# Moving the sixth part of the modulation product from the prompt attention into the sample attention

## The chip, the core and the metric

The kernel runs on one core of a Trainium2 chip. The metric is the device time of one execution in microseconds. TensorE is called PE here (PEld for its weight loads), VectorE DVE, ScalarE ACT, GpSimd POOL and SyncE SP. SP and POOL issue the transfers that matter here, each into a queue of its own.

## The reference

One decoder step for a prompt of 256 tokens and 8 sample sequences of one token each that share all weights. Cut to what the change touches:

```python
def _layer(x, c, pos, mixer, w_ada, b_ada, norm1_g, w_in, ..., norm2_g, w_gate, w_up, w_down):
    mod = jnp.einsum('bd,de->be', jax.nn.silu(c), w_ada) + b_ada      # w_ada (2048, 6*2048)
    shift1, scale1, gate1, shift2, scale2, gate2 = jnp.split(mod[:, None, :], 6, axis=-1)
    h = _rmsnorm(x, norm1_g) * (1 + scale1) + shift1
    q_nsa, kv_nsa, g_nsa, q_dil, kv_dil, g_merge = _project(h, w_in, pos)
    o_nsa, o_dil, states = mixer(q_nsa, kv_nsa, g_nsa, q_dil, kv_dil)
    ...
    x = x + gate1 * mix
    h = _rmsnorm(x, norm2_g) * (1 + scale2) + shift2
    f = jax.nn.silu(jnp.einsum('btd,df->btf', h, w_gate)) * jnp.einsum('btd,df->btf', h, w_up)
    x = x + gate2 * jnp.einsum('btf,fd->btd', f, w_down)

def _mixer_sample(q_nsa, kv_nsa, g_nsa, q_dil, kv_dil, *, cache_sel, cache_win, cache_dil1, ...):
    o_cmp, p_cmp = _cmp_attend(q_nsa, kvc, pos)           # compressed keys
    idx = _select_blocks(p_cmp, pos, ns)                  # 16 blocks of 64 keys by rank
    o_sel = _sel_attend(q_nsa, kvg, idx, pos)             # the selected blocks
    o_win, _ = _shared_attend(q_nsa, kvw[:, :, 0], kvw[:, :, 1], wmask)   # the last 512 keys
    o_nsa = _nsa_combine(g_nsa, o_cmp, o_sel, o_win)
    o_dil = _dilated_mix(q_dil, seqs, ...)                # three dilated windows
```

The modulation product has six parts of 2048 columns. The sixth is gate2, which is used only at the end of the layer.

## The kernel before

The program runs stage by stage, and each engine carries out its own list in order: norm and projection (to 522 us of the span), prompt attention (522 to 663.5), sample attention (663.5 to 754 and its tail to 773.5), then merge, output projection and feed-forward (to the end).

**The modulation product** is cut into 48 steps, eight for each part. A step loads 256 rows of `w_ada` by 2048 columns, 2 MB, into one of four 2 MB slots (`ada_load`, L561) and runs eight products of 512 columns on PE (`ada`, L778, L788; the profile counts 16). After a part's eighth step ACT copies the sums out (`ada_out`), PE turns them by four transposes (`ada_turn`, L793), and DVE adds the bias (`ada_mod`, L1825). Two parts are computed in the first norm, one in the projection, and the last three, 24 steps, in the prompt attention. Step `a` of these takes slot `(a - NA2 + 3) % 4`, so its load waits until step `a - 4` is done.

**The prompt attention** is a loop of 24 units (`UNITS`): eight dilated ones (head by half of the queries), then 16 of the other kind. In turn u PE makes the scores of unit u (L934 or L939), one step of the modulation product if `UNIT_OF_STEP` places one there, the transposes of the probabilities of unit u-1 (L947), and the products with the values of unit u-2 (L959 to L968). DVE masks and scales (L2092 to L2119), ACT takes the exponentials and empties the banks. Between the units DVE also runs the selection of blocks for the samples (`select`, L1984), which needs two tables that SP loads at L604 and L605 behind the load of step `NA2 + 13`. The first page of selected keys is gathered by POOL as soon as the sample queries are made; the next ones as slots come free.

**The sample attention** loops over the eight samples: `turn_keys` (L1041) transposes five blocks of keys, four of them from the sample's page and the fifth from the local window; `key_scores` (L1056) multiplies them with the queries. On every second sample `pair_probs` (L1073) transposes the probabilities of the pair before, and `pair_values` (L1087) multiplies them with the values of its pages and windows. ACT and DVE copy the transposed keys out in turn, from two banks. A page is 2 MB, gathered by POOL (`selected_gathers`, L698) into one of five slots: four of the modulation slots and one of its own; page w waits until page w-5 is used. The local rows of a sample are one load of 512 KB (L617) into one of three buffers. Then come 24 steps of dilated keys and scores (`dil_keys`, `dil_scores`) on rows that SP loads into the same five slots as they come free (`dil_load`, L606, six loads of 256 KB for a slot), the stage's tail, and the merge, whose first weights SP loads (L626) as soon as the dilated keys have freed their slot.

The placing of the steps in the units, and what ends the loop, are the lines

```python
    UNIT_OF_STEP = {NA2 + i: i if i < 2 else i - 1 for i in range(NF)}   # L533
        pe.wait_ge(*dve_.at("mod", ADA_PARTS - 1))                       # before the samples
```

Of the kernel before, what the change touches and what calls it, by code (L numbers as in the profile page):

```python
# [183 lines left out]
def program(nc, i_, o_, ctx, seen):  # L184
# [147 lines left out]
    win = [at(a, 1024).rearrange("p (t f) -> p t f", t=4) for a in win_at]  # L332
    SW = 656
    S = [at(z_qk.take(SW), SW), at(z_const.take(SW), SW)]
    PTW = 4 * P + P + 2 * P
    PTs = [at(z_const.take(PTW), PTW) for n in range(2)]
    Sw = at(z_at.take(256), 256).rearrange("p (c u r h) -> p c u r h", c=4, u=2, r=2)
    oR = at(z_at.take(2048), 2048).rearrange("p (c u r f) -> p c u r f", c=4, u=2, r=2)
    st_e = at(z_const.take(P), P)
# [4 lines left out]
    USES = 16  # L344

    def g_slot(w):

        return (slot3, ring0, ring0 + SLOT, ring0 + 2 * SLOT, xT0)[w % 5]
# [35 lines left out]
    NA1, NA2 = ADA_FIRST * ADA_STEPS, ADA_LAST * ADA_STEPS  # L384
# [6 lines left out]
    def ada_slot(a):  # L391

        return (a + 2) % 3 if a < NA1 else 3 if a < NA2 else (a - NA2 + 3) % 4
# [5 lines left out]
    def ada_banks(part_):  # L399

        return (bank[3], bank[1]) if part_ < ADA_FIRST else (bank[1], bank[1]) if part_ < ADA_LAST else (bank[6], bank[7])
# [28 lines left out]
    rows_of_tiles = {ADA_FIRST: mem[:, tmV0 + 1024:tmV0 + 1536]}  # L430
# [40 lines left out]
    win_in = [signal(f"window{s}_in") for s in range(3)]  # L471
# [60 lines left out]
    NF = NA - NA2  # L532
    UNIT_OF_STEP = {NA2 + i: i if i < 2 else i - 1 for i in range(NF)}  # L533
    PART_END = {UNIT_OF_STEP[(p + 1) * ADA_STEPS - 1]: p for p in range(ADA_LAST, ADA_PARTS)}
    TURN_AT = {10: ADA_LAST, 21: ADA_LAST + 1, NU + 1: ADA_LAST + 2}
    assert NF == 3 * ADA_STEPS and max(PART_END) == NU - 2

# [15 lines left out]
    def _(sp):  # L553
# [44 lines left out]
        for a in range(NA2 + 4, NA):  # L598
# [7 lines left out]
        def dil_load(w):  # L606

            kv, q = (w - 8) // 4, w % 4
            sp.wait_ge(*pe_.at("used", w - 5))
            for b in (2 * q, 2 * q + 1):  # L610
                for g, (_, d) in enumerate(DIL):
                    src = i_[f"cache_dil{g + 1}_kv"][0, b].rearrange("(n r) s h d -> n r s (h d)", r=d)[:, 0, kv]
                    sp.dma_start(dil_rows(kv, b, g), src)\
                        .then_inc(*slot_in[w % 5].mark(*(("use", w) if (b % 2, g) == (1, NG - 1) else ()), by=16))
# [1830 lines left out]
```

## Time and profile before

| | us |
|---|---|
| median of three runs | 1940.17 (1936.37 to 1943.34) |
| the profiled execution, its own time | 1936.3 |
| span of its trace | 1934.5 |
| prompt attention (523 to 663.5) | 140.5 |
| loop over the samples (663.5 to 726) | 62.5 |
| dilated part of the samples (726 to 753.6) | 27.6 |
| tail to the first product of the merge (753.6 to 773.5) | 19.9 |

The span leaves out 1.8 us of the execution. Since all stages follow one another on PE, a stage that becomes longer or shorter moves everything behind it.

The rows are read as follows. A row of the timeline gives start, length, engine, line, operation, tiles, shape and count, and in square brackets how long the engine was idle before and what ended that. A row of the stretches gives for each engine the busy time and the number of instructions, then the granted share of PE's full clock (2.4 GHz; 0.5 would be the lower level of 1.2 GHz throughout), the share of time in which the 16 DMA engines were busy, and what they moved in GB/s. A row of the issues gives tensor, queue, count, size of one, and the median time from issue to landing.

### The profile page before, as it was taken

To read this page: it belongs to the slowest core of one execution; us is meant where nothing else is said; L and a number is where in the kernel's file an instruction comes from. 1 tells how busy PE (TensorE), PEld (TensorE's weight loads), DVE (VectorE), ACT (ScalarE), POOL (GpSimd) and SP (SyncE) were. 2 spreads that over 40 slices of the span, in tenths; PEclk is the share of its full clock that TensorE was granted. 3 is DMA by queue.
4 is the path that set the end of the run, shared out by engine and by line. 5 is a ranking of instruction groups with operands and counts; after the bars stand their busy time and mean duration, and the time that the engine had idled before them with its cause. 6 is when DMAs were issued, how large, how long until landed. Compare 5 with 4: busy or idle time off the path is not lost.

```text
span 1934.5 us, 35692 instructions
## 1 busy us (share of the span) xinstructions
PE 1850.6 (96%) x15365; PEld 1697.5 (88%) x15365; DVE 976.1 (50%) x1622; ACT 749.9 (39%) x1101; POOL 58.3 (3%) x108
## 2 busy tenths in 40 slices
PE   7988999999998889999999989999999999999997
PEld 4556999999954556999999989999999999999996
DVE  3337466654366623644447674444444444745454
ACT  3437333344344533533334353333333333633332
POOL 0000000000000000000000000000000000000000
PEclk9999999999999989999999989999999999999999
DMA  9991978887699768878788857777787777787881
GB/s 391 420 366 44 311 218 259 254 251 191 207 422 420 313 236 301 282 230 258 235 253 293 279 189 262 262 273 285 259 288 260 260 260 241 245 302 266 275 278 45
DMA packets 336548, 516.65 MB, mean 267 GB/s; under 512 B 8913, under 2 KB 310393, under 8 KB 319657
## 3 DMA queue, kind: packets, MB, share of 16 engines
q1 hardware_dynamic: 316450, 371.69, 57.8%
q0 software_dynamic: 5248, 125.73, 16.5%
q10 hardware_dynamic: 14752, 17.83, 3.5%
q8 instruction: 73, 1.20, 0.3%
q14 instruction: 25, 0.20, 0.0%
HBM read 506.32 MB, written 101.07 MB: 314 GB/s over the span
## 4 chain that ended last, share of the span: by engine, by line
PE 87%; DMA 6%; DVE 4%; ACT 2%; issue 1%; SPq 0%; DVEq 0%; ACTq 0%
PE bank L1221 19%; PE bank L1222 19%; PE bank L1223 19%; PE bank L897 5%; PE bank L898 5%; PE bank L899 5%; DMA piece<-in_w_ada 4%; PE bank L788 3%; PE bank L825 2%; DMA mem<-in_cache_win_kv 1%; DMA piece<-in_w_in 1%; PE bank L814 1%; PE bank L1100 1%; PE bank L1120 1%; PE bank L755 1%
## 5 line engine op out<-in xcount | busy, mean ns | idle before, releaser
L1221 PE MATMUL bank<-piece,piece 128*128 128x264 f32 x3040 | 865.0, 285 | 3.2 <-DVE piece L2213 2.3
L1222 PE MATMUL bank<-piece,piece 128*128 128x264 f32 x3040 | 865.9, 285 | 0.0
L1223 PE MATMUL bank<-piece,piece 128*128 128x264 f32 x3040 | 864.3, 284 | 0.0
L2218 DVE TENSOR_TENSOR piece<-piece,piece 128x2048 fp32r<-128x2048 f32 (+2 forms) x216 | 441.0, 2053 | 477.0 <-ACT piece L1651 477.0
L1651 ACT CAST piece<-piece 128x2048 fp32r<-128x2048 f32 (+2 forms) x216 | 369.1, 1716 | 550.1 <-PE bank L1223 498.6
L1221 PEld LDWEIGHTS bank<-piece,piece 128*128 128x128 f32 x3040 | 573.4, 189 | 3.8 <-DVE piece L2218 3.8
L1223 PEld LDWEIGHTS bank<-piece,piece 128*128 128x128 f32 x3040 | 573.7, 189 | 0.0
L1222 PEld LDWEIGHTS bank<-piece,piece 128*128 128x128 f32 x3040 | 573.0, 188 | 0.0
L897 PE MATMUL bank<-piece,piece 128*128 128x264 f32 (+1 forms) x816 | 235.2, 288 | 0.0
L898 PE MATMUL bank<-piece,piece 128*128 128x264 f32 (+1 forms) x816 | 232.2, 285 | 0.0
L899 PE MATMUL bank<-piece,piece 128*128 128x264 f32 (+1 forms) x816 | 231.6, 284 | 0.0
L1849 DVE TENSOR_TENSOR piece<-piece,piece 128x2048 fp32r<-128x2048 f32 (+1 forms) x51 | 115.6, 2266 | 143.6 <-ACT piece L1384 143.6
L1384 ACT CAST piece<-piece 128x2048 fp32r<-128x2048 f32 (+1 forms) x51 | 96.2, 1887 | 190.1 <-PE bank L899 184.5
L897 PEld LDWEIGHTS bank<-piece,piece 128*128 128x128 f32 (+1 forms) x816 | 152.8, 187 | 4.2 <-issue 3.4
L898 PEld LDWEIGHTS bank<-piece,piece 128*128 128x128 f32 (+1 forms) x816 | 152.7, 187 | 0.1
L899 PEld LDWEIGHTS bank<-piece,piece 128*128 128x128 f32 (+1 forms) x816 | 152.5, 187 | 0.0
L788 PE MATMUL bank<-piece,mem 128*32 128x512 f32 x768 | 99.3, 638 | 14.4 <-DMA piece<-in_w_ada 13.4
L1873 DVE COPY mem<-bank 64x256 f32<-64x256 f32 x128 | 54.0, 422 | 65.9 <-PE bank L814 62.7
L788 PEld LDWEIGHTS bank<-piece,mem 128*32 128x32 f32 x768 | 21.0, 113 | 57.6 <-issue 38.1
L825 PE MATMUL bank<-mem 128*128 128x256 f32 x256 | 61.8, 397 | 7.3 <-DVE mem L1873 3.8
L1395 ACT COPY mem<-bank 64x256 f32<-64x256 f32 x128 | 46.8, 366 | 52.2 <-PE bank L814 49.6
L825 PEld LDWEIGHTS bank<-mem 128*128 128x128 f32 x256 | 49.6, 199 | 15.9 <-ACT mem L1395 5.7
(345 smaller groups left out, 1302.5 us busy)
## 6 DMA issues: line engine op xcount, KB each, us to landing
piece<-in_w_ada SPq DMA_DIRECT2D x48, 2048.0 KB, 15.5
out_s_dil<-in_cache_dil_kv POOLq DMA_DIRECT2D x64, 1023.5 KB, 6.3
piece<-in_w_in SPq DMA_DIRECT2D x50, 1024.0 KB, 5.8
piece<-in_w_gate SPq DMA_DIRECT2D x22, 2048.0 KB, 9.8
piece<-in_w_up SPq DMA_DIRECT2D x22, 2048.0 KB, 8.2
piece<-in_w_down SPq DMA_DIRECT2D x32, 1408.0 KB, 7.1
piece<-in_w_in SPq DMA_DIRECT2D x16, 2048.0 KB, 8.4
piece<-in_w_out SPq DMA_DIRECT2D x8, 2048.0 KB, 8.5
```

Source lines behind the costliest of these rows:

```text
L788: last = mm(ada_banks(part_)[0][32 * j:32 * j + 32, :], siluP[:, step * ADA_K + k, :], ada_block(a)[:, k, j * 512:(j + 1) * 512], start=(s ...
L825: last = mm(bank[0][:, kv * 256:(kv + 1) * 256], w1p[:, kv, l, :, :].rearrange("p j e -> p (j e)"), both[:, l], start=(l == 0), stop=(l == 7))
L897: mm(out, w_high[:, k, :], half_tile(n1_high[k]), start=(k == 0), stop=False)
L898: mm(out, w_high[:, k, :], half_tile(n1_low[k]), start=False, stop=False)
L899: last = mm(out, w_low[:, k, :], half_tile(n1_high[k]), start=False, stop=(k == KT - 1))
L1221: mm(out, w_high[:, k, :], half_tile(x_high[k]), start=(start and k == first_tile), stop=False)
L1222: mm(out, w_high[:, k, :], half_tile(x_low[k]), start=False, stop=False)
L1223: last = mm(out, w_low[:, k, :], half_tile(x_high[k]), start=False, stop=(stop and k == len(x_high) - 1))
L1384: cp(chunk_piece(chunk_high(n), n, F32R), chunk_piece(chunk_low(n), n, F32)).then_inc(*act_.mark("w_high", n))
L1651: cp(half_chunk(buffer, k_tiles), raw).then_inc(done, 1)
L1849: v.tensor_tensor(chunk_piece(a, n, F32R), chunk_piece(a, n, F32), chunk_piece(chunk_high(n), n, F32R).bitcast(F32), ALU.subtract).then_in ...
L2218: v.tensor_tensor(half_chunk(a, k_tiles, f, CW), raw, half_chunk(buffer, k_tiles).bitcast(F32), ALU.subtract)\
```

## The change

- The prompt attention keeps 16 steps, at the units `i * 11 // 8`. The sixth part's eight steps move into the loop over the samples, one for a sample, between `turn_keys` and `key_scores`. All eight use one slot (the one at `xT0`), and their sums go to bank 3, where the transposed part of the sums is put too.
- Since that slot is taken, the pages have four slots: page w waits until page w-4 is used. The dilated rows keep five, with another order of loads.
- The local rows come in two loads of 256 KB, keys and values, of 512-byte pieces; keys have two buffers, values four.
- Transposed keys go through three banks instead of two, and the scores of all pairs through one bank; the small transposes of `pair_probs` go to bank 2 and are shorter.
- `ada_turn` and `ada_mod` of the sixth part move into the dilated part. The wait before the samples is for the fifth part.

```diff
-    UNIT_OF_STEP = {NA2 + i: i if i < 2 else i - 1 for i in range(NF)}
-    TURN_AT = {10: ADA_LAST, 21: ADA_LAST + 1, NU + 1: ADA_LAST + 2}
+    UNIT_OF_STEP = {NA2 + i: i * 11 // 8 for i in range(NF)}
+    TURN_AT = {12: ADA_LAST, 22: ADA_LAST + 1}
...
+    SLOT_OF = [0, 3, 1, 2] * 2 + [0, 3, 4, 1, 2, 0, 3, 4]
+    USE_BEFORE = {8: 4, 9: 5, 11: 6, 12: 7, 13: 8, 14: 9, 15: 10}
...
-        return (slot3, ring0, ring0 + SLOT, ring0 + 2 * SLOT, xT0)[w % 5]
+        return (slot3, ring0, ring0 + SLOT, ring0 + 2 * SLOT, xT0)[SLOT_OF[w]]
...
+    def key_bank(y):
+        return bank[(4, 5, 0)[y % 3]]
+    def dil_bank(z):
+        return bank[(5, 4, 1)[z % 3]]
...
-        return (a + 2) % 3 if a < NA1 else 3 if a < NA2 else (a - NA2 + 3) % 4
+        return (a + 2) % 3 if a < NA1 else 3 if a < NA2 or a >= NA3 else (a - NA2 + 3) % 4
...
-        for a in range(NA2 + 4, NA):
+        for a in range(NA2 + 4, NA3 + 1):
             sp.wait_ge(*pe_.at("ada", a - 4))
             ada_load(a)
...
         for b in range(B):
-            sp.wait_ge(*(dve_.at("am") if b == 0 else pe_.at("s", NU - 1) if b < 3 else pe_.at("win_used", b - 3)))
-            sp.dma_start(win[b % 3], i_["cache_win_kv"][0, b].rearrange("(p t) s h d -> p t (s h d)", t=4))\
-                .then_inc(*win_in[b % 3].mark("use", b, by=16))
-            if b >= 6:
-                dil_load(b + 2)
-        for w in range(B + 2, USES):
+            rows_of_window = i_["cache_win_kv"][0, b].rearrange("(p t) s h d -> p t s (h d)", t=4)
+            sp.wait_ge(*(dve_.at("am") if b == 0 else pe_.at("s", NU - 1) if b == 1 else pe_.at("ky", 5 * b - 6)))
+            sp.dma_start(win_k[b % 2], rows_of_window[:, :, 0, :]).then_inc(*win_k_in[b % 2].mark("use", b, by=16))
+            if b >= 4:
+                sp.wait_ge(*pe_.at("win_used", b - 4))
+            sp.dma_start(win_v[b % 4], rows_of_window[:, :, 1, :]).then_inc(*win_v_in[b % 4].mark("use", b, by=16))
+            if b:
+                sp.wait_ge(*pe_.at("ada", NA3 + b - 1))
+                ada_load(NA3 + b)
+        for w in (8, 9, 10, 13, 11, 12, 14, 15):
             dil_load(w)
...
-                elif w < 5:
-                    pool.wait_ge(*pe_.at("ada", NA - 4 + w % 4))
+                elif w < 4:
+                    pool.wait_ge(*pe_.at("ada", NA3 - (1, 3, 2)[w - 1]))
                 else:
-                    pool.wait_ge(*pe_.at("used", w - 5))
+                    pool.wait_ge(*pe_.at("used", w - 4))
...
-                if y >= 2:
-                    pe.wait_ge(*copier(y - 2).at("ky", y - 2))
+                if y >= 3:
+                    pe.wait_ge(*copier(y - 3).at("ky", y - 3))
...
-        pe.wait_ge(*dve_.at("mod", ADA_PARTS - 1))
+        pe.wait_ge(*dve_.at("mod", ADA_PARTS - 2))
         for b in range(B):
             turn_keys(b)
+            ada(NA3 + b)
             if b % 2 == 0 and b:
                 pair_probs(b // 2 - 1)
...
         dil_steps(0, 6)
         pair_probs(3)
-        pe.wait_ge(*dve_.at("swin", 3))
+        ada_turn(ADA_PARTS - 1)
+        dil_steps(6, 9)
+        pe.wait_ge(*dve_.at("pt", "s", 3))
```

Where this moves instructions: PE's list at units 1 to 4 of the prompt attention. L939 (L954 after) are scores, L788 (L803) the products of a step. Before:

```order
L939 MATMUL bank<-mem 128x256 [waits dve_step]
L939 MATMUL bank<-mem 128x256 x2
L788 MATMUL bank<-piece_60,mem 32x512 [waits ada_weights0_in]
L788 MATMUL bank<-piece_60,mem 32x512 x7
L788 MATMUL bank<-piece_62,mem 32x512 [waits ada_weights1_in]
L788 MATMUL bank<-piece_62,mem 32x512 x7
L947 MATMUL bank<-mem 128x128 [waits dve_step]
```

After, the same place:

```order
L954 MATMUL bank<-mem 128x256 [waits dve_step]
L954 MATMUL bank<-mem 128x256 x2
L803 MATMUL bank<-piece_60,mem 32x512 [waits ada_weights0_in]
L803 MATMUL bank<-piece_60,mem 32x512 x7
L962 MATMUL bank<-mem 128x128 [waits dve_step]
```

Unit 1 has one step instead of two, and units 3, 7, 10, 14, 18, 21 and 22 have none any more.

SP's list around the loads of the samples (`in_cache_win` local rows, `in_w_ada` steps, `in_cache_dil` dilated rows). Before:

```order
L564 DMA piece_57<-in_w_ada 128x2x2048 [waits pe_step]
L617 DMA mem<-in_cache_win_kv 128x1024 [waits dve_step]
L617 DMA mem<-in_cache_win_kv 128x1024 [waits pe_step] x6
L613 DMA mem<-in_cache_dil_kv 128x512 [waits pe_step]
L613 DMA mem<-in_cache_dil_kv 128x512 x5
L617 DMA mem<-in_cache_win_kv 128x1024 [waits pe_step]
```

After, from sample 2 to the first value rows of sample 5:

```order
L629 DMA mem<-in_cache_win_kv 128x4x128 [waits pe_step]
L632 DMA mem<-in_cache_win_kv 128x4x128
L575 DMA piece_110<-in_w_ada 128x2x2048 [waits pe_step]
L629 DMA mem<-in_cache_win_kv 128x4x128 [waits pe_step]
L632 DMA mem<-in_cache_win_kv 128x4x128
L575 DMA piece_110<-in_w_ada 128x2x2048 [waits pe_step]
L629 DMA mem<-in_cache_win_kv 128x4x128 [waits pe_step]
L632 DMA mem<-in_cache_win_kv 128x4x128 [waits pe_step]
L575 DMA piece_110<-in_w_ada 128x2x2048 [waits pe_step]
L629 DMA mem<-in_cache_win_kv 128x4x128 [waits pe_step]
L632 DMA mem<-in_cache_win_kv 128x4x128 [waits pe_step]
```

Between the local rows of two samples stands a 2 MB load, always into the same buffer (`piece_110`), and it waits for PE's step before.

PE's list at the second sample (sample 1). L1052 (L1067) are transposes of keys, L1063 (L1078) their scores. Before:

```order
L1052 MATMUL bank<-mem 128x128 [waits act_step,window1_in]
L1052 MATMUL bank<-mem 128x128 x3
L1063 MATMUL bank<-mem 32x512 [waits dve_step]
L1063 MATMUL bank<-mem 32x512 x3
L1068 MATMUL bank<-mem 32x128 [waits act_step]
```

After:

```order
L1067 MATMUL bank<-mem 128x128 [waits dve_step,window_keys1_in]
L1067 MATMUL bank<-mem 128x128 x3
L803 MATMUL bank<-piece_110,mem 32x512 [waits ada_weights3_in]
L803 MATMUL bank<-piece_110,mem 32x512 x7
L1078 MATMUL bank<-mem 32x512 [waits act_step]
L1078 MATMUL bank<-mem 32x512 [waits dve_step]
```

The step stands between the last transpose and the first scores, with a wait for its load.

## Rows read from the trace of the kernel before

**Rows 1.** The stretches of the stages, with busy time, granted clock and DMA.

```profile
523.00:564.90 41.90, 41.53 (x368) 25.03 (x366) 22.07 (x83) 16.20 (x38) 0.00 (x0) 0.96 1.01 420
564.90:614.70 49.80, 43.08 (x383) 23.15 (x386) 33.53 (x185) 24.17 (x89) 0.94 (x1) 0.93 1.01 420
614.70:639.70 25.00, 22.53 (x190) 11.62 (x183) 22.25 (x97) 11.21 (x43) 0.03 (x1) 0.93 1.01 421
639.70:663.50 23.80, 19.38 (x180) 12.46 (x180) 14.63 (x83) 13.18 (x47) 3.71 (x4) 1.00 0.99 404
663.50:682.70 19.20, 16.93 (x210) 11.28 (x210) 6.76 (x15) 6.87 (x14) 0.94 (x1) 1.00 0.15 57
682.70:726.00 43.30, 34.66 (x382) 22.25 (x381) 12.14 (x28) 13.93 (x28) 1.87 (x2) 0.88 0.71 263
```

**Rows 2.** Timeline of PE in the prompt attention: three steps, two idle waits, the last turn.

```profile
575.83 1.92 PE L788 MATMUL bank<-piece,mem 128*32 128x512 f32 x16 [0.48 <-DMA piece<-in_w_ada]
...
591.09 3.64 PE L788 MATMUL bank<-piece,mem 128*32 128x512 f32 x16 [5.14 <-DMA piece<-in_w_ada]
...
657.52 1.09 PE L947 MATMUL bank<-mem 128*128 128x128 f32 x8 [2.37 <-DVE mem L2105]
...
662.28 0.66 PE L799 MATMUL bank<-mem 128*128 128x128 f32 x4
663.54 1.06 PE L1052 MATMUL bank<-mem 128*128 128x128 f32 x8 [0.60 <-DVE mem L1829]
```

**Rows 3.** Timeline of DVE there: query copies, then one pair of units.

```profile
575.00 0.27 DVE L1993 MEMSET mem<- 128x256 f32 x1
...
577.26 0.28 DVE L2092 CUSTOM_DVE_ANT_0 mem<-bank,mem 128x128 f32<-128x128 f32 x1
...
598.18 0.42 DVE L2092 CUSTOM_DVE_ANT_0 mem<-bank,mem 128x256 f32<-128x256 f32 x1 [8.27 <-PE bank L934]
...
606.08 0.48 DVE L2105 TENSOR_SCALAR mem<-mem 128x128 f32<-128x128 f32 x2
```

**Rows 4.** Issues with landing times: single loads, tables, pages, local rows, merge weights.

```profile
piece<-in_w_ada SPq DMA_DIRECT2D x1, 2048.0 KB, 7.3
...
mem<-in_const SPq DMA_DIRECT2D x1, 544.5 KB, 15.2
...
mem<-in_cache_sel_kv,runs POOLq DMA_INDIRECT x1, 9.6
...
mem<-in_cache_win_kv SPq DMA_DIRECT2D x1, 512.0 KB, 10.8
mem<-in_cache_sel_kv,runs POOLq DMA_INDIRECT x1, 13.0
...
mem<-in_cache_win_kv SPq DMA_DIRECT2D x1, 512.0 KB, 3.4
...
piece<-in_w_in SPq DMA_DIRECT2D x1, 2048.0 KB, 15.1
```

**Rows 5.** Timeline of PE in the loop over the samples.

```profile
676.65 0.60 PE L1080 MATMUL bank<-mem 128*128 128x128 f32 x4
...
677.50 1.06 PE L1063 MATMUL bank<-mem 128*32 128x512 f32 x8
...
682.68 1.09 PE L1052 MATMUL bank<-mem 128*128 128x128 f32 x8
684.01 1.20 PE L1052 MATMUL bank<-mem 128*128 128x128 f32 x8 [0.24 <-ACT mem L1592]
...
686.00 1.06 PE L1063 MATMUL bank<-mem 128*32 128x512 f32 x8
...
693.67 0.73 PE L1052 MATMUL bank<-mem 128*128 128x128 f32 x4 [2.76 <-DMA mem<-in_cache_win_kv]
...
695.83 1.89 PE L1063 MATMUL bank<-mem 128*32 128x512 f32 x8
```

**Rows 6.** Timeline of PE at the start of the merge.

```profile
773.49 0.56 PE L1221 MATMUL bank<-piece,piece 128*128 128x264 f32 x1 [2.27 <-DVE piece L2213]
```

More of the change, by code:

```diff
@@ L383, in program @@
     ADA_FIRST, ADA_LAST = 2, 3
-    NA1, NA2 = ADA_FIRST * ADA_STEPS, ADA_LAST * ADA_STEPS
+    NA1, NA2, NA3 = ADA_FIRST * ADA_STEPS, ADA_LAST * ADA_STEPS, (ADA_PARTS - 1) * ADA_STEPS
     X_OF_STEP = [a * 5 // 4 for a in range(NA1)]
@@ L470, in program @@
     pages_in = [signal(f"pages{s}_in") for s in range(3)]
-    win_in = [signal(f"window{s}_in") for s in range(3)]
+    win_k_in = [signal(f"window_keys{s}_in") for s in range(2)]
+    win_v_in = [signal(f"window_values{s}_in") for s in range(4)]
     caches_copied = signal("caches_copied")
@@ L531, in program @@
     NU = len(UNITS)
-    NF = NA - NA2
-    UNIT_OF_STEP = {NA2 + i: i if i < 2 else i - 1 for i in range(NF)}
-    PART_END = {UNIT_OF_STEP[(p + 1) * ADA_STEPS - 1]: p for p in range(ADA_LAST, ADA_PARTS)}
-    TURN_AT = {10: ADA_LAST, 21: ADA_LAST + 1, NU + 1: ADA_LAST + 2}
-    assert NF == 3 * ADA_STEPS and max(PART_END) == NU - 2
+    NF = NA3 - NA2
+    UNIT_OF_STEP = {NA2 + i: i * 11 // 8 for i in range(NF)}
+    PART_END = {UNIT_OF_STEP[(p + 1) * ADA_STEPS - 1]: p for p in range(ADA_LAST, ADA_PARTS - 1)}
+    TURN_AT = {12: ADA_LAST, 22: ADA_LAST + 1}
+    assert NF == 2 * ADA_STEPS and max(PART_END) < 22 and NA - NA3 == B
     def blocks(u):
@@ L1045, in turn_keys @@
                 if i == 0:
-                    pe.wait_ge(*slot_pages[b % 5].at("use", b))
+                    pe.wait_ge(*slot_pages[SLOT_OF[b]].at("use", b))
                 if i == 4:
-                    pe.wait_ge(*win_in[b % 3].at("use", b))
-                if y >= 2:
-                    pe.wait_ge(*copier(y - 2).at("ky", y - 2))
+                    pe.wait_ge(*win_k_in[b % 2].at("use", b))
+                if y >= 3:
+                    pe.wait_ge(*copier(y - 3).at("ky", y - 3))
                 for t in range(4):
-                    last = turn(bank[4 + y % 2][:, t * P:(t + 1) * P],
-                                page(b)[:, 4 * i + t, 0:P] if i < 4 else win[b % 3][:, t, 0:P], ident)
+                    last = turn(key_bank(y)[:, t * P:(t + 1) * P],
+                                page(b)[:, 4 * i + t, 0:P] if i < 4 else win_k[b % 2][:, t, :], ident)
                 last.then_inc(*pe_.mark("ky", y))
@@ L1058, in key_scores @@
             c, b2 = b // 2, b % 2
-            if b2 == 0 and c >= 2:
-                pe.wait_ge(*dve_.at("smask", c - 2))
-            pe.wait_ge(*dve_.at("ky", 5 * b + 3))
+            if b2 == 0 and c:
+                pe.wait_ge(*dve_.at("smask", c - 1))
             for g in range(4):
-                mm(bank[c % 2][32 * g:32 * g + 32, :], qb[:, b, :], key_buffer(5 * b + g), start=(b2 == 0), stop=(b2 == 1))
+                pe.wait_ge(*copier(5 * b + g).at("ky", 5 * b + g))
+                mm(bank[1][32 * g:32 * g + 32, :], qb[:, b, :], key_buffer(5 * b + g), start=(b2 == 0), stop=(b2 == 1))
             if b2 == 0 and c:
-                pe.wait_ge(*dve_.at("swin", c - 1))
+                pe.wait_ge(*dve_.at("pt", "s", c - 1))
             pe.wait_ge(*act_.at("ky", 5 * b + 4))
@@ L1081, in pair_probs @@
             last.then_inc(*pe_.mark("spt", c))
-            turn(bank[3][:, 0:P], S[c % 2][:, 528:656], ident)
+            turn(bank[2][:, 144:272], S[c % 2][:, 528:656], ident)
             for r in range(2):
-                last = turn(bank[3][0:B, (1 + r) * P:(2 + r) * P], S[c % 2][:, 512 + r * B:520 + r * B], ident)
+                last = turn(bank[2][0:B, 272 + 32 * r:304 + 32 * r], S[c % 2][0:32, 512 + r * B:520 + r * B], ident[0:32, 0:32])
             last.then_inc(*pe_.mark("spw", c))
@@ L1098, in pair_values @@
                         for g in range(4):
-                            values = page(b)[:, 4 * g + t, P:2 * P] if r == 0 else win[b % 3][:, g, P:2 * P]
+                            values = page(b)[:, 4 * g + t, P:2 * P] if r == 0 else win_v[b % 4][:, g, :]
                             mm(bank[7][32 * g:32 * g + 32, z:z + P], probs_[:, t * P + 32 * g:t * P + 32 * g + 32], values,
                                start=(t == 0), stop=(g > 0 and t == 3 - 3 * r))
-                    last = mm(bank[7][0:32, z:z + P], PTs[c % 2][0:B, (5 + r) * P:(5 + r) * P + 32], tmS[0:B, 2 * (r + 1) + 1, :],
+                    last = mm(bank[7][0:32, z:z + P], PTs[c % 2][0:B, 5 * P + 32 * r:5 * P + 32 * r + 32], tmS[0:B, 2 * (r + 1) + 1, :],
                               start=False, stop=True)
@@ L2124, in _ @@
             select(u)
-        ada_mod(ADA_PARTS - 1)
         def softmax(c):
```

59 lines of the change are left out of this document (33 added, 26 removed).

## The prediction

> **What bounds the kernel now.** I read the stretches of the stages first, since their shares tell which resource is full in which stage; then the timelines of PE and DVE in the stages that the change touches; then the issues, for how long a load takes alone and beside others. In the prompt attention the DMA engines are busy all the time at about 420 GB/s until 663.5 [rows 1]; 2 MB at that rate are 5.0 us. Yet the limit changes inside it. In the first 41.9 us PE is busy for 41.53. In the next 49.8 PE has 43.08 of work, and its steps start just as their loads land (idle 0.48 at 575.83); once it waits 5.14, at 591.09, and the step behind that wait takes 3.64 instead of 1.92, at the lower of the two clocks [rows 2]. In 614.7 to 639.7 DVE is busy for 22.25 of 25.0 and PE for 22.53, and in the last 23.8 neither is full [rows 1]. In the loop over the samples the DMA is busy for 0.15 of the first 19.2 us and 0.71 of the next 43.3 [rows 1]; that free time is what the change takes. PE works there for 16.93 + 34.66 of 62.5 us and waits now and then for local rows (2.76 at 693.67) [rows 5].
>
> **Units.** Eight steps leave. A step is 1.92 [rows 2]; its last products overlap what follows, and I count 1.85.
> - Units 0 to 7 have six steps instead of nine. PE is full there, so 3 x 1.85 = 5.5 go.
> - Units 8 to 15 have six instead of eight. PE's work without steps is 43.08 - 8 x 1.85 - 1.72 (the low clock) = 26.6, or 6.6 for a pair of units. DVE needs 8.3 for a pair (598.18 to the end of the row at 606.08, with little idle), and its copies of sample queries 2.2 in one pair (575.00 to 577.26) [rows 3]; the selection's later work has no row here, and I allow it 1.7 in another pair, between nothing and those 2.2. A pair with two steps is then bound by PE at 10.3, one with one step by DVE at 10.5 and 10.0. The tables for the selection are issued behind load NA2 + 13, which now waits for the step in unit 12 instead of unit 8; they took 15.2 from issue to landing [rows 4], and DVE may wait for them: from nothing, if the loads ahead are done, to some 6; I take 3. That makes 10.3 + 10.5 + 10.3 + 10.0 + 3 = 44.1 for 49.8, so 5.7 less. Without the 3 and with PE alone as the limit, 37.7, so 12 less.
> - Units 16 to 19: DVE is nearly full [rows 1], nothing goes. Units 20 to 23 lose two steps of 1.85 beside work of DVE: I take 1.5 between 0 and 3.7.
> - The last turn (0.66) and the wait for its sums (0.60) before the samples [rows 2] go: 1.25.
>
> Sum 14, with 10 and 20 as ends (the load that is no longer there can free DMA time for nothing but the pages, which are early anyway).
>
> **Loop.** The step of sample b needs load b, load b waits for step b-1 (one slot), and PE's list holds the keys of b ahead of the step and the scores of b behind it. So the loop is one chain: load, step, load. A lone 2 MB load took 7.3 [rows 4], 2.3 more than its bytes. Seven of them make 51, and seven steps of 1.9 lie between them. While a load is on its way PE does the scores and the next keys (scores from 1.06 up and keys 3.3, from 682.68 to 686.00: about 4.5 in all, hidden), and after every second sample also probabilities and values: 676.65 to 686.00 is 9.35, of which 0.24 is a wait for a key bank that the third bank takes away [rows 5], so about 9.2, longer than a lone load. So the gaps between steps, without disturbance, are 7.3 and 9.2 in turn: 4 x 7.3 + 3 x 9.2 = 56.8. With the keys of sample 0 (3.0, from the 3.36 of 663.54 to 666.90 less bank waits), the first step (1.9), seven more (13.3) and the last scores (1.3), 76.3 is the floor, 13.8 over 62.5.
>
> Above the floor come two things. First, the pages now have four slots, so pages 4 to 7 are gathered inside this loop, each as a pair of samples is done, at the time of a step's load. A page took 9.6 with little beside it and 13.0 beside local rows [rows 4]. Where a load shares the engines with a page, both of 2 MB, its gap is 2.3 + 2 x 5.0 = 12.3; I give that to two gaps, behind pages 4 and 5 and behind 6 and 7, where a lone load would be 7.3, and 0.4 to one more: 10.4. The bounds are none, if the pages are ahead, and three such gaps. In bytes: 57 GB/s over 19.2 us and 263 over 43.3 [rows 1] are 12.5 MB, the seven loads add 14.7, and 27.2 MB at 420 are 65 us, so the DMA alone would not make it longer than the chain. Second, the clock: behind an idle 5.14 a step took 3.64 for 1.92 [rows 2], and behind 2.76 the scores took 1.89 for 1.06 [rows 5], while behind 2.37 eight transposes were as fast as ever (1.09 at 657.52) [rows 2]. The gaps of 7.3 leave PE idle for 7.3 - 4.5 = 2.8, the shared ones more. I take two steps at 1.7 extra and two half so, 5.1. Sum: 76.3 + 10.4 + 5.1 = 91.8 for 62.5, so 29 longer; the ends are +14 and +36.
>
> A rule of the Trainium skill speaks against the change here: "TensorE: Matmul & The Clock Gate", section "HAM oscillation — how this bites in real kernels", says that short bursts of matmuls with a wait for a load between them start each at the lower clock again. By it all seven steps would be at 3.6, and the loop some 7 longer than I have it; the rows show it behind 5.14 and 2.76 and not behind 2.37, so I keep 5.1 in the sum and the rest as a rival.
>
> **End.** The step of turn and sums (0.66) goes into the dilated part, on the path at most, +0.7. The merge's first weights took 15.1 from their issue [rows 4], and PE waits 2.27 at the merge's start [rows 6], named with DVE; in SP's list they follow the dilated loads as before, but these loads are spread over five slots in another order and are issued earlier, which leaves less ahead of them. I take the 2.27 away; the ends are -3 and +1. Sum -1.6. Keys in three banks and the shorter transposes lie under the loads: nothing; if they were not, the 0.24 by transposes is what they are worth.
>
> **Sum** against the profiled execution of 1936.3: -14 + 29 - 1.6 = +13.4, which is 1949.7. That execution is 3.9 below the median of 1940.2, so on the median 1953.6; since most of my open ends in the loop point down (a gap of 12.3 is a full collision), I say 1952.
>
> **Rivals.**
> - *Not slower: loads and pages don't meet and the clock stays up.* If the pages are gathered while PE runs the values, and land before the next load starts, the gaps are 7.3 and 9.2 and the loop 76.3: -14 + 13.8 - 1.6 = -2, so 1938; with 20 from the units 1932. It decides where the gaps behind samples 2 and 4 are under 9 and the steps stay at 1.9. For it: the first page's 9.6 includes a lone gather, and the total of bytes fits. Against it: page 4 can't start before the values of sample 0, which lie late in a gap of 9.2, and the load is issued some 5 later. Chance 0.27, about half of it below 1934.
> - *The clock drops at every step:* the loop 7 longer, 1959. It needs PE idle for more than about 2.8 in each gap. Chance 0.1.
> - *Units give only 8:* if the tables come 6 late and DVE is full in units 8 to 23, the prompt attention shortens by 5.5 + 1 + 1.25, so 1958. For it: DVE's 22.25 of 25. Chance 0.1.
> - *Local rows starve beside pages.* Rows of 512 KB took 10.8 beside pages and 3.4 alone [rows 4]; now they come in pieces of 512 bytes, in two loads, on the queue ahead of the step's load of the sample after. If they take twice as long beside a page, the loads behind them start later, about 4 twice: 1960. Chance 0.05.
>
> **Numbers.** My forecast has 0.48, and the rivals 0.27, 0.1, 0.1 and 0.05. A measurement of this kernel can tell about 0.3%, 5.8 us, from no change, so "same" is 1934.4 to 1946. The forecast's own spread (1943 to 1962) puts 0.05 of it into "same"; the first rival gives 0.14 to faster and 0.13 to same. So faster 0.14, same 0.18, slower 0.68. The range reaches down to that rival with all of the units' gain, 1932, and up to the ends of the loop, 1966.
>
> **What would show it.** In the profile after: the prompt attention ends 10 to 20 earlier, with PE full to unit 7 and DVE full from unit 16; in the loop the seven loads are each issued right behind the step before, 9 to 14 apart, and PE's idle time ahead of the steps is named with `in_w_ada`; steps of 1.9 or 3.6 tell the clock; DMA busy about 0.7 over the loop, not 1. The merge's start without its wait shows the end. The forecast is wrong if the steps in the loop stand less than 10.5 apart on average (then the first rival), or if the prompt attention shortens by less than 10 or more than 20.

## The result, and the profile after

The changed kernel takes 1959.6 us in the median of four runs (1957.0 to 1962.1) against 1938.3 for the kernel before (1934.8 to 1943.3): a ratio of 1.0114, with a 95% interval of 1.0090 to 1.0139. It is slower by about 1.1%. The forecast was 1952, in a range of 1932 to 1966.

The two profiled executions differ by 21.2 us of span (1934.5 and 1955.7). To see where, cut both at four events that each kernel has on PE: the first scores of the first unit, the first transposed keys of sample 0, the first transposed dilated keys, and the first product of the merge. The stretches between them (us, then busy time and instructions of PE, PEld, DVE, ACT and POOL, the granted clock, the DMA share, GB/s) are the prompt attention and the loop over the samples in the kernel before:

```profile
522.33:663.54 141.21, 127.19 (x1121) 72.93 (x1120) 92.49 (x445) 65.23 (x218) 4.68 (x5) 0.95 1.01 416
663.54:725.97 62.43, 51.56 (x590) 33.47 (x590) 18.90 (x43) 20.79 (x42) 2.81 (x3) 0.92 0.53 199
```

and in the changed kernel the same two, with the dilated part and tail behind them:

```profile
521.34:654.09 132.75, 116.90 (x989) 71.86 (x988) 91.70 (x444) 64.06 (x217) 3.76 (x4) 0.90 0.80 319
654.09:751.10 97.01, 68.74 (x717) 39.58 (x717) 20.07 (x49) 21.02 (x42) 3.75 (x4) 0.82 0.78 294
751.10:797.32 46.22, 45.31 (x685) 33.07 (x685) 19.18 (x46) 18.71 (x44) 0.00 (x0) 0.89 0.87 296
```

| stretch | before | after | difference | predicted |
|---|---|---|---|---|
| start to first unit | 522.33 | 521.34 | -1.0 | 0 |
| prompt attention | 141.21 | 132.75 | -8.5 | -14 |
| loop over the samples | 62.43 | 97.01 | +34.6 | +29 |
| dilated part and tail | 47.52 | 46.22 | -1.3 | -1.6 |
| merge to the end | 1161.0 | 1158.4 | -2.6 | 0 |
| sum | | | +21.2 | +13.4 |

The DMA engines, full throughout the prompt attention before [rows 1], are now busy for 0.80 of it. In the loop PE has 68.74 us of work in 97.01: it stands still for 28 us, and the granted clock is 0.82.

The timeline of PE shows where it stands. Here are the eight steps of the loop (L803), and the two waits for a page at the keys (L1067):

```profile
657.27 1.92 PE L803 MATMUL bank<-piece,mem 128*32 128x512 f32 x16
666.92 3.64 PE L803 MATMUL bank<-piece,mem 128*32 128x512 f32 x16 [4.10 <-DMA piece<-in_w_ada]
678.18 1.93 PE L803 MATMUL bank<-piece,mem 128*32 128x512 f32 x16 [1.87 <-DMA piece<-in_w_ada]
688.88 1.92 PE L803 MATMUL bank<-piece,mem 128*32 128x512 f32 x16 [0.22 <-DMA piece<-in_w_ada]
695.15 3.49 PE L1067 MATMUL bank<-mem 128*128 128x128 f32 x20 [3.25 <-DMA mem<-in_cache_sel_kv,runs]
705.55 3.64 PE L803 MATMUL bank<-piece,mem 128*32 128x512 f32 x16 [6.90 <-DMA piece<-in_w_ada]
718.05 1.92 PE L803 MATMUL bank<-piece,mem 128*32 128x512 f32 x16
724.91 4.53 PE L1067 MATMUL bank<-mem 128*128 128x128 f32 x20 [3.83 <-DMA mem<-in_cache_sel_kv,runs]
734.51 3.25 PE L803 MATMUL bank<-piece,mem 128*32 128x512 f32 x16 [5.08 <-DMA piece<-in_w_ada]
746.24 1.92 PE L803 MATMUL bank<-piece,mem 128*32 128x512 f32 x16
```

From start to start the steps stand 9.7, 11.3, 10.7, 16.7, 12.5, 16.5 and 11.7 us apart, 12.7 on average. The chain of waits through the longest gap (start, length, what) has nothing in it but the load and the step on either side:

```profile
689.94 0.90 PE bank L803 x8
690.85 0.02 issue
690.86 14.64 DMA piece<-in_w_ada
705.50 0.04 issue
705.55 3.64 PE bank L803 x16
```

The load is issued 0.02 us behind the last product of the step before, as the single slot demands, and takes 14.64 us where a lone one took 7.3 [rows 4]. Two pages were issued at 684.4 and 686.4, and all three landed between 695 and 706. The loop also ends in a wait, for the dilated rows, whose loads stand behind the last step's load on SP's queue:

```profile
751.10 1.09 PE L1138 MATMUL bank<-mem 128*128 128x128 f32 x8 [1.83 <-DMA mem<-in_cache_dil_kv]
```

The prompt attention is not free of waits either. In unit 14 PE now waits for the tables of the selection, and what follows, the scores and the step of unit 15, runs at the lower clock:

```profile
593.34 0.64 PE L1035 MATMUL bank<-mem 128*32 128x127 f32 x16 [2.95 <-DMA mem<-in_const]
593.91 1.00 PE L1038 MATMUL bank<-mem 8*128 8x192 f32 x2
594.84 2.08 PE L949 MATMUL bank<-mem 64*128 64x256 f32 x8
596.85 3.64 PE L803 MATMUL bank<-piece,mem 128*32 128x512 f32 x16
```

### The profile page after: what moved, and what is told of

It is laid out like the page before. It is cut to its first block, busy times and chain, and to the rows that moved or that the text cites. A ratio compares the mean times of both kernels' runs of the same rounds, so it can differ in the third digit from the quotient of the medians.

```text
span 1955.7 us, 35705 instructions
## 1 busy us (share of the span) xinstructions
PE 1855.6 (95%) x15365; PEld 1700.7 (87%) x15365; DVE 975.0 (50%) x1622; ACT 749.9 (38%) x1101; POOL 58.4 (3%) x108
## 4 chain that ended last, share of the span: by engine, by line
PE 85%; DVE 6%; DMA 6%; ACT 2%; issue 1%; SPq 0%; DVEq 0%; ACTq 0%
PE bank L1242 19%; PE bank L1243 19%; PE bank L1244 19%; PE bank L912 5%; PE bank L913 5%; PE bank L914 5%; DMA piece<-in_w_ada 4%; PE bank L803 4%; PE bank L840 2%; PE bank L829 1%; DMA mem<-in_const 1%; PE bank L1138 1%; DVE mem L2115 1%; DVE mem L2128 1%; PE bank L770 1%
## 5 line engine op out<-in xcount | busy, mean ns | idle before, releaser
L803 PE MATMUL bank<-piece,mem 128*32 128x512 f32 x768 | 105.3, 671 | 24.9 <-DMA piece<-in_w_ada 24.5
L803 PEld LDWEIGHTS bank<-piece,mem 128*32 128x32 f32 x768 | 21.5, 117 | 70.2 <-issue 40.2
## 6 DMA issues: line engine op xcount, KB each, us to landing
piece<-in_w_ada SPq DMA_DIRECT2D x48, 2048.0 KB, 10.6
```

The source lines that it names most:

```text
L803: last = mm(ada_banks(part_)[0][32 * j:32 * j + 32, :], siluP[:, step * ADA_K + k, :], ada_block(a)[:, k, j * 512:(j + 1) * 512], start=(s ...
```

## The experiments

**Theory.** The loop is one chain of load and step through a single slot; two of its loads collide with pairs of pages. **Rivals:** the products themselves and a slower clock are the cost; the loop is short of DMA bandwidth; the other parts of the change (banks, local rows) cost something. For each kernel the table gives the two stretches, cut at the same events of its one profiled execution; the four kernels that keep the changed kernel's prompt attention as it is took 130.8 to 133.0 for it.

| kernel | prompt attention | loop | median, us | ratio to before, 95% interval |
|---|---|---|---|---|
| before | 141.2 | 62.4 | | |
| after | 132.8 | 97.0 | 1959.6 | 1.0114 (1.0090 to 1.0139) |
| noloads | 133.0 | 65.7 | 1929.0 (one run) | |
| nopages | 132.8 | 86.3 | 1945.7 (one run) | |
| halves | 130.8 | 83.9 | 1945.0 | 1.0038 (1.0021 to 1.0056) |
| halves_nopages | 132.9 | 66.7 | 1928.7 (one run) | |
| halves_tables | 125.9 | 85.1 | 1941.8 | 1.0005 (0.9985 to 1.0024) |
| halves_late | 126.9 | 84.1 | 1941.9 | 1.0015 (1.0000 to 1.0029) |
| banks_alone | 147.0 | 50.5 | 1929.0 | 0.9930 (0.9906 to 0.9953) |
| two_key_banks | 141.2 | 52.5 | 1926.4 (one run) | |
| late_rows | 141.1 | 64.0 | 1940.6 (one run) | |
| late_page | 147.5 | 50.5 | 1930.0 | 0.9961 (0.9942 to 0.9979) |

**Loads out of the loop (noloads).** The steps stay, and all wait for the first load only.

```diff
             if b:
                 sp.wait_ge(*pe_.at("ada", NA3 + b - 1))
-                ada_load(NA3 + b)
```

> The eight steps stay in the loop over the samples, but the seven loads between them are left out, so steps 1 to 7 multiply the weights of step 0 again. Theory (the loop is a chain of load and step through one slot): the idle time ahead of the steps goes, and the loop from the first keys to the first dilated keys, 97.0 us in the changed kernel, falls to 62.4 + 8 x 1.85 = 77 less what the third bank saves, so 73 to 78, and all steps take 1.92. Rival (the products themselves and a slow clock are the cost): the loop stays above 88.

The loop falls from 97.0 to 65.7 us, below what was expected:

```profile
656.62:722.33 65.71, 60.81 (x718) 36.38 (x718) 18.64 (x45) 20.89 (x42) 3.75 (x4) 0.97 0.57 209
```

Eight steps are in it, the granted clock is 0.97, and it is only 3.3 us longer than the loop before, which had none. So the loads cost 31.3 us, waits and lower clock together, and the products alone are not what made the loop so long. That the loop came out shorter than expected says that the rest of the change had taken some 12 us out of it; banks_alone, below, looks at that.

**Pages 4 to 7 out of it (nopages).** The loads stay; samples 4 to 7 wait for, and use, pages 0 to 3.

```diff
-            for w in range(B):
+            for w in range(4):
                 if w == 0:
                     pool.wait_ge(*dve_.at("sample_q"))
```

> Pages 4 to 7 are left out; samples 4 to 7 use the pages of samples 0 to 3 again. The seven loads of the steps stay. Theory (two of the seven loads are held up by a pair of pages: 14.64 and 14.44 us from issue to landing, where the others took 7.4 to 8.7): these two fall to 7.3 to 8.7, the steps stand 9 to 11 apart, and the loop takes 97.0 - 2 x 6 - 2 x 1.7 (steps at the lower clock behind the longest waits) = 80 to 83. Rival (the single slot alone makes the loop long, pages add little): above 90.

```profile
653.67:739.96 86.29, 67.41 (x718) 36.86 (x718) 19.86 (x49) 21.24 (x42) 0.00 (x0) 0.87 0.66 234
```

The issues of its loop (count, size, median us to landing) show that the seven loads are now lone ones, and local rows with them:

```profile
piece<-in_w_ada SPq DMA_DIRECT2D x7, 2048.0 KB, 7.3
```

The loop lost 10.7 us, less than the 14 to 17 that the theory gave. The times between the steps fell by 12.6, as it had them; but where it took two slow steps away, four of the seven now ran at the lower clock, one more than in the changed kernel, and the eight steps took 1.6 us longer.

```profile
668.08 3.64 PE L803 MATMUL bank<-piece,mem 128*32 128x512 f32 x16 [5.65 <-DMA piece<-in_w_ada]
679.13 3.45 PE L803 MATMUL bank<-piece,mem 128*32 128x512 f32 x16 [2.42 <-DMA piece<-in_w_ada]
...
700.61 3.64 PE L803 MATMUL bank<-piece,mem 128*32 128x512 f32 x16 [2.59 <-DMA piece<-in_w_ada]
...
722.89 3.37 PE L803 MATMUL bank<-piece,mem 128*32 128x512 f32 x16 [2.62 <-DMA piece<-in_w_ada]
```

So of the 31.3 us taking the pages out saves 10.7, and the chain, with the clock that it slows, leaves 20.6, at a DMA share of 0.66. Want of bandwidth is not what makes this loop 86 us long; that part of the theory holds, only not in its size.

**The step in two halves (halves).** The same bytes through the same slot, as two loads of 1 MB with waits of their own; the second half of the products stands behind the scores.

```diff
-                sp.wait_ge(*pe_.at("ada", NA3 + b - 1))
-                ada_load(NA3 + b)
+                for k in range(ADA_K):
+                    sp.wait_ge(*pe_.at("ada_half", NA3 + b - 1, k))
+                    ada_half_load(NA3 + b, k)
...
             turn_keys(b)
-            ada(NA3 + b)
+            ada_half(NA3 + b, 0)
...
             key_scores(b)
+            ada_half(NA3 + b, 1)
```

> Each load of 2 MB is cut into two of 1 MB, one for each of the two row blocks of a step, with its own wait; the second half of a step's products stands behind the scores. The bytes, the slot and the pages stay. Theory (chain through one slot): the next load of each half is issued while PE still works, a lone half takes about 2.3 + 2.5 = 4.8 us, less than the 5.2 of PE's work up to its next use, so most waits go: loop 74 to 84 instead of 97.0, the whole 1937 to 1947. Rival (the loop is short of DMA bandwidth: 29 MB at 0.42 MB per us are 70 us, and the pages come when the loads come): the loop stays above 90, the whole above 1952.

The loop takes 83.9 us, just inside what was expected, and the whole 1945.0. The chain can be cut without a byte less. Two things changed here, the cut slot and the later place of half the products; no run tells them apart. What is left stands mostly behind pages, as the longest waits show:

```profile
691.05 3.61 PE L1089 MATMUL bank<-mem 128*128 128x128 f32 x20 [3.77 <-DMA mem<-in_cache_sel_kv,runs]
698.30 1.94 PE L823 MATMUL bank<-piece,mem 128*32 128x512 f32 x8 [3.64 <-DMA piece<-in_w_ada]
...
718.15 4.53 PE L1089 MATMUL bank<-mem 128*128 128x128 f32 x20 [4.60 <-DMA mem<-in_cache_sel_kv,runs]
```

**Halves without pages 4 to 7 (halves_nopages).** Both edits together.

> The kernel halves (83.9 us of loop) without pages 4 to 7, samples 4 to 7 using pages 0 to 3 again. Theory (what is left over the 65.7 us of the loop without loads is half loads that stand behind pages, and pages behind half loads): the loop 66 to 72, steps at 1.06 a half. Rival (the chain through one slot still costs, pages or not): above 76.

```profile
657.50:724.20 66.70, 60.24 (x718) 34.68 (x718) 20.38 (x50) 20.55 (x42) 0.00 (x0) 0.99 0.86 304
```

66.7 us, 1.0 over the loop without any step loads (which had its pages), and the granted clock is 0.99. With the slot cut in two, loads cost next to nothing as long as no page shares the engines. The two causes, chain and pages, account for 30.3 of the 31.3 us. They can't be split for good: the pages cost 10.7 with the whole slot (97.0 to 86.3) and 17.2 with the cut one (83.9 to 66.7). With pages and half loads present, halves has the DMA engines busy for 0.91 of the loop at 337 GB/s, so they are nearly full there; that this is its limit was not tested.

```profile
654.56:738.42 83.86, 65.95 (x717) 39.33 (x717) 20.09 (x48) 20.77 (x42) 3.74 (x4) 0.88 0.91 337
```

**The tables two loads earlier (halves_tables).**

```diff
-            if a == NA2 + 13:
+            if a == NA2 + 11:
                 sp.wait_ge(*dve_.at("sample_q"))
```

> The kernel halves with the two tables of the selection issued two loads earlier (behind load NA2 + 11). In the changed kernel PE waits 2.95 us for them in unit 14, and the scores and the step behind that wait run at the lower clock (2.08 and 3.64 for 1.13 and 1.92). Theory: both go, the prompt attention is 4 to 6 us shorter (130.8 in halves), the whole 1938 to 1942. Rival (DVE's work sets the length of units 14 to 23, so the time turns up there): the prompt attention less than 2 us shorter, the whole 1943 to 1946.

```profile
522.59:648.52 125.93, 111.59 (x990) 69.61 (x988) 91.77 (x444) 63.91 (x217) 3.76 (x4) 0.95 0.84 336
```

The prompt attention is 4.8 us shorter than in halves, as expected, and the whole kernel can't be told from the one before. Now it is 141.2 - 125.9 = 15.3 us shorter than before. That would be 1.91 for each of the eight steps that left, their full time on PE; but it did not come that way, as the next run shows.

**The sixteen steps at units 7 to 22 (halves_late).** The tables stand behind load NA2 + 6 here. If DVE set the pace behind unit 8, steps would be free there, and units 0 to 7 could give up more.

```diff
-    UNIT_OF_STEP = {NA2 + i: i * 11 // 8 for i in range(NF)}
+    UNIT_OF_STEP = {NA2 + i: 7 + i for i in range(NF)}
-    TURN_AT = {12: ADA_LAST, 22: ADA_LAST + 1}
+    TURN_AT = {22: ADA_LAST, NU + 1: ADA_LAST + 1}
```

> The kernel halves with the 16 steps of the prompt attention at units 7 to 22, one each, instead of two in three units from 0 to 20; the tables of the selection stand behind load NA2 + 6, the turns of both parts at the end. Theory (the prompt attention got only 8.5 us shorter for eight steps fewer, since behind unit 8 DVE sets the time and the steps taken out there free nothing): units 0 to 7, where PE was full, lose six more steps, about 11 us, DVE becomes their limit at 22 to 28 us of 37.7, and units 8 to 23 take their steps beside DVE's work at little cost: the prompt attention 114 to 122 (130.8 in halves, 125.9 with the tables moved), the whole 1928 to 1937. Rival (each step costs PE's 1.85 wherever it stands): the prompt attention within 3 us of 125.9, the whole 1939 to 1944.

```profile
524.14:651.03 126.89, 112.16 (x990) 71.78 (x988) 92.00 (x444) 64.41 (x217) 3.75 (x4) 0.95 0.81 326
```

126.9 against 125.9: the theory's number falls, and the rival's comes out. Its reason does not. Cut at the first scores of units 8, 16 and 20, with the steps in each stretch in brackets:

| units | before | after | halves_tables | halves_late |
|---|---|---|---|---|
| 0 to 7 | 42.6 (9) | 37.7 (6) | 37.7 (6) | 34.5 (1) |
| 8 to 15 | 47.9 (8) | 43.5 (6) | 37.3 (6) | 39.7 (8) |
| 16 to 19 | 24.0 (4) | 24.6 (3) | 24.0 (3) | 24.0 (4) |
| 20 to the end | 26.7 (3) | 27.0 (1) | 26.9 (1) | 28.8 (3) |

Units 16 to 19 take the same time with four steps and with three, while DVE is busy for 21.1 to 21.5 us of it (before, halves_tables, halves_late):

```profile
612.85:636.80 23.95, 21.73 (x184) 11.54 (x182) 21.09 (x90) 10.32 (x40) 0.00 (x0) 0.93 1.01 421
597.62:621.58 23.96, 19.97 (x168) 10.95 (x166) 21.52 (x93) 10.33 (x40) 0.00 (x0) 0.93 0.46 184
598.33:622.28 23.95, 20.18 (x183) 10.94 (x181) 21.09 (x90) 10.33 (x40) 0.00 (x0) 1.00 1.01 420
```

So the steps there are free, as the theory had it, and the three that the change took out behind unit 15 gave nothing (24.0 and 26.7 before, 24.6 and 27.0 after). Two more behind unit 19, with a second turn, cost 1.8 in halves_late. What failed is the gain in units 0 to 7: five steps fewer give only 3.2 us, since PE then waits 4.9 us in all for DVE and ACT. Of the 15.3 us of halves_tables 4.9 come from units 0 to 7 and 10.6 from units 8 to 15, and of these 6.9 are the wait of 5.14 for a load and the slow step behind it [rows 2], which are gone; 8.6 us are left for the five steps. That the whole comes to 1.91 for each of eight is chance.

**The move undone, the rest kept (banks_alone).** The sixth part is back in the units with its placement of before, and pages have five slots.

```diff
-    UNIT_OF_STEP = {NA2 + i: i * 11 // 8 for i in range(NF)}
+    UNIT_OF_STEP = {NA2 + i: i if i < 2 else i - 1 for i in range(NF)}
...
             turn_keys(b)
-            ada(NA3 + b)
```

> The sixth part is back in the units of the prompt attention, placed as before, with five slots for pages; three key banks, one score bank, the split local rows and the shorter transposes of the changed kernel stay. Theory: what made the kernel slower is the move alone; the rest takes waits for banks (about 3 us for ACT's copies, 3 for DVE's) out of a loop that nothing else then bounds: the loop 56 to 62 instead of 62.4, the whole 1931 to 1938. Rival (the local rows in 512-byte pieces or the single score bank cost by themselves): above 1942.

```profile
670.69:721.21 50.52, 47.18 (x589) 33.59 (x589) 18.02 (x43) 21.23 (x42) 2.82 (x3) 0.96 0.70 246
```

The loop takes 50.5 us, 12 less than before and far below the 56 to 62 expected. This kernel is faster than both: 1929.0, ratio 0.9930 (0.9906 to 0.9953). And 50.5 plus eight steps of 1.92 is 65.9, the loop of noloads (65.7). That it comes so close is in part luck: noloads waits 3.4 us for pages, and here the first 20 transposes ran at the lower clock, 4.39 us for the 2.60 that they take elsewhere.

**Which of the rest it is (two_key_banks, late_rows).** First, two key banks again:

```diff
-        return bank[(4, 5, 0)[y % 3]]
+        return bank[4 + y % 2]
```

> The kernel banks_alone (sixth part in the units, the rest of the change kept; loop 50.5 us against 62.4 before) with two key banks again instead of three; one score bank and the split local rows stay. Theory (the third bank takes out the 13 waits for copies, 3.1 us, and the copies that follow): the loop is 53 to 56, so the larger part of the 12 us comes from local rows that arrive in time and a clock that stays up. Rival (the banks are all of it): 60 to 63.

52.5 us, slightly below the range. The waits for ACT's copies return with 3.1 us in 13 waits (waiting group, then total, count, longest):

```profile
PE bank L1063 <- ACT mem L1606: 3.1, 13, 0.3
```

They cost 2.0, or more, since this loop ran at a granted clock of 1.00 and that of banks_alone at 0.96. In the whole kernel (1926.4, one run) they don't show beside the 1921.0 to 1931.0 of banks_alone.

Second, three banks, but the key rows of samples 3 to 7, and so the value rows behind them on the same queue, loaded as late as in the kernel before:

```diff
-                      else pe_.at("ky", 5 * b - 6)))
+                      else pe_.at("ky", 5 * b - 6) if b == 2 else pe_.at("win_used", b - 3)))
```

> The kernel banks_alone (loop 50.5 us) with the loads of the local key rows of samples 3 to 7 issued as late as in the kernel before, when the values of the sample three before are done; banks and everything else as in banks_alone. Theory (of the 12 us between the loops of 62.4 and 50.5 the third bank has 2.0; the rest is local rows that come in time and the clock that stays up without that wait): waits for local rows of 2 to 3 us come back at samples 3 and 5, with slow products behind them, and the loop is 56 to 62. Rival (the early rows are not it): 50 to 53.

The loop is back at 64.0 us, with two waits for local rows, and one at its end for the dilated rows, which stand behind them on SP's queue:

```profile
697.76 1.11 PE L1063 MATMUL bank<-mem 128*128 128x128 f32 x4 [7.93 <-DMA mem<-in_cache_win_kv]
...
715.56 0.66 PE L1063 MATMUL bank<-mem 128*128 128x128 f32 x4 [2.60 <-DMA mem<-in_cache_win_kv]
...
730.25 1.09 PE L1134 MATMUL bank<-mem 128*128 128x128 f32 x7 [4.20 <-DMA mem<-in_cache_dil_kv]
```

So the rows that come early are worth 13.5 us here, more than the whole gain of 11.9: this loop is worse than the one before, where PE waited 4.7 us for local rows and not 10.5, and none at the end. The larger part of the gain is theirs all the same, since two_key_banks, which has them and two key banks, is 9.9 us below the loop before; the exact share is open. Issued late, they stand beside two pages (all issued at 682 to 685) and then beside one (705 to 708); with keys and values in separate buffers, the keys of a sample can be loaded as soon as the keys of the sample two before are transposed.

**Page 0 later (late_page).** An attempt at a still faster kernel, on banks_alone.

```diff
-                    pool.wait_ge(*dve_.at("sample_q"))
+                    pool.wait_ge(*pe_.at("ada", NA - 9))
```

> The kernel banks_alone with the gather of page 0 put off from the time the sample queries are made to the step of unit 14; nothing else moves. In banks_alone PE waits 5.16 us for the step load that shares the DMA engines with this page and the tables, and the step behind it runs at the lower clock (3.64). Theory: 2 MB less at that time, 5.0 us at 420 GB/s, take that wait out: the whole 4 to 7 us below banks_alone (1929), and the page still lands before the samples begin. Rival (the prompt attention is bound by DVE and by all bytes together, so the wait turns up later): within 2 us of banks_alone.

It gave nothing: 1930.0 against 1929.0 for banks_alone. The wait of 5.16 us came back elsewhere:

```profile
595.35 1.92 PE L799 MATMUL bank<-piece,mem 128*32 128x512 f32 x16 [2.21 <-DMA piece<-in_w_ada]
...
615.17 3.64 PE L799 MATMUL bank<-piece,mem 128*32 128x512 f32 x16 [4.22 <-DMA piece<-in_w_ada]
```

The rival's number holds, and these two waits, 6.4 us together, are what it said: with 24 steps in it the prompt attention keeps the DMA engines full (0.99), and 2 MB put off there are 2 MB in the way later.

## Why the prediction was right, and where it was off

- **The direction and the mechanism of the loop held.** The loop became one chain of load and step through one slot (noloads takes 31.3 us out, halves_nopages gets the same to 1.0 with all loads in place, though without four pages), the prompt attention gave back less than that, and the sum was a loss. Every load was issued right behind the step before, and the steps stand 12.7 apart on average, over the 10.5 from which the "not slower" rival would have decided.
- **But one of its own signs of being wrong came true.** The prompt attention shortened by 8.5, less than the 10 that it named, and the rival "units give only 8" (7.75 and 1958, chance 0.1) lies nearer to what was measured (8.5 and 1959.6) than the forecast of 14 and 1952. The measured time is in the range because that reached up to the ends of the loop; the two large terms were off by 5.5 and 5.6, both upwards.
- **Loop: +29 predicted, +34.6 measured.** From the timeline of PE, term by term in the forecast's own parts (a gap is the time from the end of a step to the start of the next):

| part of the loop | predicted | after | nopages |
|---|---|---|---|
| keys of sample 0 | 3.0 | 3.2 | 3.2 |
| eight steps, with the clock | 15.2 + 5.1 = 20.3 | 20.1 | 21.8 |
| seven gaps, with the pages | 56.8 + 10.4 = 67.2 | 70.8 | 58.2 |
| last scores, to the first dilated keys | 1.3 | 2.9 | 3.1 |
| sum | 91.8 | 97.0 | 86.3 |

- **Pages: too small.** The two collisions were where they were put, behind samples 3 and 5, but these gaps took 14.75 and 14.54 and not 12.3: the load shared with two pages and local rows, not with one page. The three gaps with values in them were 8.5 to 8.9 and not 9.2, which hid 1.5 of the 4.7.
- **Clock: right in this kernel.** The eight steps took 20.1 for 20.3: three of the seven behind loads took 3.25 to 3.64 and four 1.92, instead of two full and two half. In nopages it was four, behind waits of 2.42 to 5.65. The rule of the Trainium skill ("TensorE: Matmul & The Clock Gate", section "HAM oscillation — how this bites in real kernels"), by which every burst behind a load starts at the lower clock, does not hold as a rule here: three of seven did so, and four in nopages. With all seven at 3.6 the eight steps would have taken 27, by an estimate from the 3.64 and 1.92 of the rows.
- **End of the loop: left out.** PE waits 1.83 us for the dilated rows, and 2.00 in nopages; the forecast let the loop end with the last scores.
- **Units: -14 predicted, -8.5 measured.** By the stretches of halves_late's table: units 0 to 7 gave 4.9 (5.5 predicted), units 8 to 15 gave 4.4 (5.7), units 16 to 19 lost 0.6 (0), and units 20 to the end, with the last turn, lost 0.2 where 2.75 was to be gained. So the largest miss is the last one: the "1.5 between 0 and 3.7" and the 1.25 of the turn came to nothing, since PE waits there 4.8 us for DVE (3.2 before) and runs at a granted clock of 0.83 (1.00 before). "DVE is nearly full, nothing goes" was right for units 16 to 19. In units 8 to 15 two errors hid each other. The tables were sized at 3 us of wait, and the wait was 2.95; left out were the slow products behind it (2.08 for 1.13, 3.64 for 1.92), and with the tables moved the stretch took 37.3 (halves_tables), 6.2 less than here and 4.2 less than in halves. The rest was priced too high, at 41.1 for these 37.3; part of that is that its 49.8 us reach into unit 16, where units 8 to 15 alone took 47.9.
- **End: -1.6 predicted, -1.3 measured** to the merge. The wait of 2.27 [rows 6] is gone. Not foreseen: the rest of the kernel is 2.6 us shorter; the merge starts at the full clock (products of 0.28 instead of 0.42; granted clock 1.00 over the first 25.7 us, where it was 0.89 over 26.5), which would be about that much. What kept the clock up at that place was not tested.
- **"Keys in three banks ... nothing"** was wrong in a way that the sum hid. Banks and early rows are worth 12 us in a loop without loads. The chain was costed from its own parts, so the loop came out near anyway; but a forecast from this line for the kernel without the move would have missed the whole gain.
- **What the sum lacked** is the price of a step in both places. The loop's 11 us of idle PE [rows 1] were waits for rows (4.7) and for the copies that free the banks (6.2), and the change removed most of them by other means. A step then costs its 1.9 us in the loop, 15.2 for eight. In the units the eight had cost 15.3 at most, with the wait for a load, and the three behind unit 15 nothing. So even with loads at no cost the move only breaks even: noloads and halves_nopages, at 1929.0 and 1928.7 in one run each, stand where banks_alone does. Free DMA time was no free PE time.

The kernel to keep is banks_alone: the change without its move. Whether its third key bank is needed for that, one run of two_key_banks can't say.

## What to carry to other kernels

Work moved to a stage with free bandwidth pays only if the engine that does it is idle there once that stage's own waits are removed, and if it was in the way in the place that it leaves; compare the cost of one step in both places, stretch by stretch, before looking at the loads. A stretch that another engine sets gives nothing back for work taken out of it: 24.0 us with four steps and with three. (A kernel that leaves those steps in their units and moves only the others was not run.) A sum that comes out at the price of a step, as 15.3 us for eight did, says little until its parts do. A load that waits for the use of its own slot makes a chain in which its whole time from issue to landing counts, but for what the engine does meanwhile: cutting the slot in two halves took 13 of 97 us without a byte less. When a change has several parts, time the parts that only carry the main idea by themselves: here they were the gain.

## What the runs showed of the hardware

- The same list of PE instructions in the prompt attention took 141.2 us in two_key_banks and 147.0 in banks_alone, at granted clocks of 0.95 and 0.91:

```profile
522.77:663.93 141.16, 127.22 (x1121) 72.94 (x1120) 92.45 (x445) 65.25 (x218) 4.67 (x5) 0.95 1.01 415
523.74:670.69 146.95, 131.53 (x1122) 75.83 (x1120) 92.52 (x445) 65.40 (x218) 4.67 (x5) 0.91 0.99 402
```

  Up to unit 20 the two agree within 0.1 us in each stretch; the whole difference lies behind it, 26.7 against 32.5 us, at granted clocks of 1.00 and 0.76. So one profiled execution of this kernel can be 6 us off in a stage where the clock fell, and a difference in that place is to be read with that; the runs of banks_alone spread from 1921.0 to 1931.0. The 8.5 of the units does not hang on it: the changed kernel's last stretch is 27.0.
- The length of an idle time alone did not decide the clock behind it. Behind the same wait of 2.37 us for DVE eight transposes took 1.09 in the kernel before [rows 2] and 1.97 in banks_alone:

```profile
661.37 1.97 PE L958 MATMUL bank<-mem 128*128 128x128 f32 x8 [2.37 <-DVE mem L2119]
```
